# Copies of the rolling key and value caches moved from the prompt's latent attention to the stage of gates

**Profile.** One profiled execution on the slowest core, in us unless ns is written; L12 is line 12 of the kernel. 1 busy time (PEld: TensorE's weight loads), 2 busy tenths in 40 slices (PEclk: granted clock), 3 DMA queues, 4 the chain that ended last, 5 costly groups with the idle time before them and its releaser, 6 DMA issues. The chain is left out here.

```text
span 2256.6 us, 39646 instructions
## 1 busy us (share of the span) xinstructions
PE 2072.3 (92%) x16992; PEld 1731.0 (77%) x16992; DVE 1172.6 (52%) x1560; ACT 634.3 (28%) x1220; POOL 149.7 (7%) x209
## 2 busy tenths in 40 slices
PE   8999967789899789978999999777999999999998
PEld 7999954565465555548898898665888889999998
DVE  5222243655688778962222335667655554444445
ACT  4000004440444233321111223354334332122111
POOL 0000000001460011110000000000000000000000
PEclk9999977879899999999999999899999999999999
DMA  6113132020697589964111130300333235223311
GB/s 206 47 46 131 38 114 85 2 62 6 221 334 286 210 298 352 354 222 171 38 51 40 54 122 10 112 20 29 122 103 97 100 128 190 84 84 103 103 29 76
DMA packets 171995, 275.19 MB, mean 122 GB/s; under 512 B 28491, under 2 KB 150323, under 8 KB 166500
## 3 DMA queue, kind: packets, MB, share of 16 engines
q1 hardware_dynamic: 156664, 155.80, 22.2%
q0 software_dynamic: 15120, 117.51, 14.2%
q10 hardware_dynamic: 92, 0.20, 0.0%
HBM read 233.98 MB, written 83.50 MB: 141 GB/s over the span
## 5 line engine op out<-in xcount | busy, mean ns | idle before, releaser
L2023 DVE TENSOR_TENSOR hT<-hT,ps 128x1032 f32<-128x1032 f32 x64 | 78.7, 1229 | 206.3 <-PE ps L1789 206.3
L1789 PE MATMUL ps<-xn_hi,mlp_w 128*128 128x344 f32 x1152 | 181.7, 319 | 0.0
L1789 PEld LDWEIGHTS ps<-xn_hi,mlp_w 128*128 128x128 f32 x1152 | 181.4, 189 | 0.2
L1789 PE MATMUL ps<-mlp_u,mlp_w 128*128 128x344 f32 x1152 | 181.3, 319 | 0.0
L1789 PEld LDWEIGHTS ps<-mlp_u,mlp_w 128*128 128x128 f32 x1152 | 180.8, 188 | 0.0
L1288 PE MATMUL ps<-mla_rt,q_now 32*32 32x256 f32 x4608 | 143.4, 382 | 13.5 <-issue 6.8
L1381 DVE STREAM_TRANSPOSE mla_rt<-qkvT 128x1536 f32<-128x1536 f32 x72 | 124.4, 1758 | 27.9 <-DMA qkvT<-in_cache_mla,page_rows 22.6
L2925 PE MATMUL ps<-xn_hi,gate_w_hi 128*128 128x344 f32 x576 | 128.0, 331 | 7.2 <-DVE gates L2480 3.1
L1288 PEld LDWEIGHTS ps<-mla_rt,q_now 32*32 32x32 f32 x4608 | 84.8, 105 | 57.1 <-issue 31.6
L2925 PE MATMUL ps<-xn_hi,win_hi 128*128 128x344 f32 x576 | 123.8, 323 | 3.5 <-DVE xn_lo L3189 3.5
L2925 PE MATMUL ps<-gates_xn_lo,gate_w_hi 128*128 128x344 f32 x576 | 123.3, 322 | 0.0
(11 more groups left out here) (461 smaller groups left out, 3532.5 us busy)
## 6 DMA issues: line engine op xcount, KB each, us to landing
out_s_dsa_w<-in_cache_dsa_w SPq DMA_DIRECT2D x8, 4094.0 KB, 81.1
u_scr<-mlp_z POOLq DMA_DIRECT2D x32, 512.0 KB, 3.1
mlp_u_raw<-u_scr POOLq DMA_DIRECT2D x32, 512.0 KB, 3.9
obT<-in_w_in SPq DMA_DIRECT2D x23, 512.0 KB
gate_w<-in_w_in SPq DMA_DIRECT2D x16, 512.0 KB, 4.0
oaT<-in_w_up SPq DMA_DIRECT2D x8, 1024.0 KB, 5.9
obT<-in_w_up SPq DMA_DIRECT2D x8, 1024.0 KB, 6.4
oaT<-in_w_down SPq DMA_DIRECT2D x32, 256.0 KB, 2.9
```

Of the source, the lines that this page charges most:

```text
L1789: last = nc.tensor.matmul(ps[:, NT * (d % 2) + t, 0:TC], wring[:, i % WS, w, k, :], x[:, k, t * TC:(t + 1) * TC], start=(k == 0 and n == 0 ...
L2023: nc.vector.tensor_tensor(h, h, ps[:, NT * (d % 2):NT * (d % 2) + NT, 0:TC], ALU.add).then_inc(drained, 1)
```

**Timings so far.**

| what | value |
|---|---|
| median of three runs | 2256.56 us |
| the profiled execution, its own time | 2258.33 us |
| its span | 2256.6 us |
| TensorE busy with matmuls | 2072.3 us (92%) |
| VectorE busy | 1172.6 us (52%) |
| 600 to 720 us (prompt's latent attention): DMA share | 0.98 to 1.02 |
| 1080 to 1240 us (gates): DMA share | 0.13 to 0.19 |
| 1080 to 1240 us: TensorE busy in each 40 us | 40.00 us |
| hT load issued by GpSimd | 1057.51 us |
| longest TensorE wait on a DMA, 560 to 1120 us | 2.1 us (`branch_w`) |

**Reference program.**

```python
for g, (w, d) in enumerate(DSA_GROUPS):          # w = 128, 512, 2048
    buf = bufs[g]                                 # (8, w, 2, 4, 64)
    kv_all = jnp.concatenate([buf, jnp.stack([k[:, :, g], v[:, :, g]], axis=2)], axis=1)
    ...
    new_bufs.append(kv_all[:, -min(w, lg + DS):])
...
merged = sigmoid(ga) * (o_a @ w_pa) + sigmoid(gb) * (o_b @ w_pb)   # ga, gb = xn @ w_in[gate columns]
h = x + merged @ w_o
h = h + cross_attn(rmsnorm(h, g_cross), mkv, w_cq, w_co)
y = h + square(relu(rmsnorm(h, g_mlp) @ w_up)) @ w_down
```

**Change tried.** SyncE no longer issues the 24 copies in the prompt's latent attention. GpSimd issues the same 24 in the stage of gates, after the load of `hT` has landed. Source, destination, order and semaphore are as they were; the issuing engine, and with it the DMA queue, is another.

```diff
@@ stage_mla, sync engine of the prompt's latent attention
-                for g, (w, _d) in enumerate(GROUPS):
-                    src, dst = ins[f"cache_dsa_w{w}"][0], outs[f"s_dsa_w{w}"][0]
-                    for b in range(NB):
-                        sp.dma_start(dst[b, 0:w - 1].rearrange("r k h d -> (r k h d)"),
-                                     src[b, 1:w].rearrange("r k h d -> (r k h d)")).then_inc(s_copy, 16)
@@ stage_rest, GpSimd of the gates
                     pool.wait_ge(merged, 2)
                     pool.dma_start(hT[:], x_scr).then_inc(h_in, 16)
                     pool.wait_ge(h_in, 16)
+                    for g, (w, _d) in enumerate(GROUPS):
+                        src, dst = ins[f"cache_dsa_w{w}"][0], outs[f"s_dsa_w{w}"][0]
+                        for b in range(NB):
+                            pool.dma_start(dst[b, 0:w - 1].rearrange("r k h d -> (r k h d)"),
+                                           src[b, 1:w].rearrange("r k h d -> (r k h d)")).then_inc(s_copy, 16)
```

**Predicted.** The prediction took TensorE to set the time, fed in the gates by weight loads with little slack. Nothing gained where copies leave, some 95 to 105 us lost in the gates: 2256.6 + 100, taken down a little, 2350 us (2275 to 2378).

**After the run.** The kernel now needs 5.2% more time.

The kernel after takes 2377.92 us (median of four runs, 2371.63 to 2379.54) against 2257.2 us for the kernel before in the same series: a ratio of 1.0524, 95% interval 1.0503 to 1.0545, or about 118 us lost by that ratio (the losses below are taken from the ratios too). The profiled execution's span is 2369.9 us.

The account below looks back on a forecast made before the run.

Parts of the forecast that it names:

- The prompt's latent attention gains nothing from the copies' leaving: Prompt's latent attention: TensorE sets the time and no wait on the path ends on the copies, so nothing gained.
- In the gates a weight load has about 11 us to spare: Gates: a weight load may land about 11 us later than in the kernel before until TensorE stands still.
- Narrow rows wait for wide pieces of the other queue, so the load waits for nearly the whole batch: Gates: each 512-byte row of a 512 KB weight load waits for a wide copy piece, so nearly the whole batch.
- The rows from which the prediction took its hint: Profile rows on 129 KB stores beside page gathers, 8.4 us against 1.9 us elsewhere, read as the cost of sharing.
- TensorE stops from 1097 to about 1198 us; with the halves and the clock 95 to 105 us, less a little for loads that slip through: 2350 us: Gates: TensorE stands until the copies end; with weight-split halves and lower clock afterwards, some 95 to 105 us lost.
- the halves: Gates: the two halves of the work on a landed weight load before its product, about 2.3 us added to the stop.
- The deduction for loads that slip through: Gates: some loads get through beside the copies, so 2256.6 + 100 was taken down a little, to 2350 us.
- Later stages are untouched: Stages after the gates: no change, since the queue is empty long before GpSimd stores the MLP's z.
- The way to the other side: Gates: narrow loads get through within 11 us slack and copies hide, near 2257 us; 15% chance of within 0.5%.

**Why the prediction held, and which term was too small.**

The main cause: 44.0 MB of copies, nearly all in packets of 64 KB, run beside loads of the gates' weights, whose packets are rows of 512 bytes. On each DMA engine the two queues take turns by packets: from 1115 to 1195 us the copies' queue sent 501 packets (26.53 MB) and the loads' queue 502 (0.26 MB), 2.55 us for a pair on an engine. At that rate the 80 packets per engine up to the end of one gate load would need 204 us, longer than the copies lasted. So a load of 512 KB that takes about 4 us alone landed after 128.8 us, just after the last copy, and TensorE stood still for 114.9 us. That is the loss: 118 us by the ratio of the times.

**"The prompt's latent attention gains nothing from the copies' leaving."** Right. With the copies left out altogether the kernel took 2261.08 us, a ratio of 1.0009 (0.9985 to 1.0033) to the kernel before. With them in their old place but issued by GpSimd it took 2256.89 us, a ratio of 0.9994. SyncE issues no load in that stage behind the copies, from 601 to 754 us, and the DMA engines' full share there had no price. One page gather that GpSimd issues there was held too: it landed after 9.7 us without the copies, 35.2 us beside them, and 70.8 us with them ahead of it on GpSimd's own queue. It was not needed so soon, and nothing was lost.

**"In the gates a weight load has about 11 us to spare."** Right for the load that was held first. The stand began at 1093.9 us, when the product before it ended, 17.6 us after that load was issued; in the kernel before it was 17.1 us (1080.03 to 1097.14 us). But it holds for every second load only: the next one was issued at 1098.18 us and its product started at 1111.98 us, 13.8 us later, so it has about 7.5 us to spare. With the copies in 2 KB pieces it is these loads that TensorE waited for.

**"Narrow rows wait for wide pieces of the other queue, so the load waits for nearly the whole batch."** Right, and shown by changing one thing at a time. With pieces of 8 KB instead of 64 KB, at the same place, queue and bytes, TensorE's waits fell from 114.9 to 65.2 us and the loss to 73 us; with 2 KB pieces, two to a packet, to 47.3 us and 51 us, while the DMA engines were as full as before. Each 512-byte packet of a load took 0.40 to 0.44 us beside 8 KB packets and 0.26 to 0.29 us beside 4 KB packets, close to one packet of the copies and one of the load in turn, and the counts of packets agree: 3272 of the copies to 3271 of the loads in 80 us with 8 KB pieces, 2403 to 2389 in 30 us with 2 KB pieces. With half of the copies the wait was 50.6 us and the loss 50 us. With the copies on ScalarE's queue the loss was the same, a ratio of 1.0523 against 1.0524. The Trainium skill, on the page "DMA: Bandwidth & Descriptors", section "Queues, rings and completion order", states that a DMA engine goes round its queues and drains a whole packet before it switches. These runs agree, with one packet for one in the counts above. The Trainium skill, on the page "DMA: Bandwidth & Descriptors", section "Issuing engines are not separate DMA queues", says that transfers interleave on the same engines whichever engine started them. The run with the copies on ScalarE's queue agrees: 495 packets of the copies to 494 of the loads in 80 us.

The rows from which the prediction took its hint, stores of 129 KB that take 8.4 us beside page gathers against 1.9 us elsewhere, gave the direction and not the size: a factor of 4.4, where the gate load went from about 4 to 128.8 us. No run shows what delays those stores.

**"TensorE stops from 1097 to about 1198 us; with the halves and the clock 95 to 105 us, less a little for loads that slip through: 2350 us."** This term was too small; the loss was 118 us, not 93 us. The measured 2377.92 us lies 0.08 us below the upper end of the stated range, 2378 us, and two of the four runs lie above it (2378.28 and 2379.54 us): that it falls inside is luck. The sum took the longest landing of one copy, 126 us, for the length of the whole batch. But a landing counts from that copy's own issue, and the issues are spread over 11.2 us: from the first issue at 1066.4 us to the last landing at 1077.6 + 126.9 = 1204.5 us the batch lasts 138 us. The rows of the kernel before had it too: issues from 585.4 to 600.8 us and up to 126.2 us more, about 142 us in all. The 138 us, less the 27.5 us for which TensorE still had work (1066.4 to 1093.9 us), and 4.3 us from the last copy's landing to the first matmul give the 114.9 us. The deduction for loads that slip through was wrong: with uncut copies no gate load did. Only the small load of `branch_w` ahead of it (128 KB, 16 rows per engine) got through, in 38.5 us, and one SyncE issue was itself blocked for 85.35 us. The lower clock cost about 2 us.

**"Later stages are untouched."** Right. From the issue of `hT` to the end the kernel before needs 2256.6 - 1057.5 = 1199.1 us and the kernel after 2369.9 - 1052.1 = 1317.8 us: 118.7 us more, of which the one wait and the slow matmuls behind it are about 117 us. (The profiled spans differ by 113.3 us only, as `hT` was issued 5.4 us earlier in the kernel after. That is scatter: without the copies it was issued at 1055.0 us, with the cut copies at 1047.4 and 1060.2 us.)

**The way to the other side**, that the copies would hide under the gates' products as they hid under the attention's, failed on the loads: both stages keep TensorE busy, but only the gates issue and need a load every 15 to 18 us, with narrow rows.

What stays open: whether still shorter packets of the copies, or longer rows of the loads, would let the loads in within their slack. Neither was tried.
